# Which core's program stands behind the branch, and what is issued ahead of it, in an eight-core decoder block

**Profile.** How to read it: one execution, slowest core, us unless ns; L and a number is a source line. 1 busy time by engine, 2 the same in 40 slices (tenths; PEclk the granted TensorE clock), 3 DMA queues, 4 the chain that set the end, 5 groups by cost and what they waited for, 6 DMA issues and landing times.

```text
span 974.7 us, 17560 instructions; the slowest of 8 cores (957.3 to 974.7 us)
## 1 busy us (share of the span) xinstructions
PE 930.2 (95%) x5538; PEld 514.6 (53%) x5538; DVE 597.9 (61%) x1056; ACT 440.9 (45%) x830; POOL 171.2 (18%) x172
## 2 busy tenths in 40 slices
PE   1989999999999999999999999999999999999997
PEld 0445546555556664455554566666666554445444
DVE  4558677677668664445757888787788772111332
ACT  3445284867687842345563533333333331113443
POOL 2000000000000104000008283333333300421000
PEclk9999999999999999999999999999999999999999
DMA  6990605200000822367472341112222269200444
GB/s 147 235 223 1 130 1 83 48 1 1 1 1 2 155 63 44 98 162 187 137 182 62 65 70 34 34 39 45 44 45 44 45 123 241 77 1 22 166 168 147
DMA packets 36439, 82.29 MB, mean 84 GB/s; under 512 B 14491, under 2 KB 14491, under 8 KB 34419
## 3 DMA queue, kind: packets, MB, share of 16 engines
q0 software_dynamic: 7344, 33.03, 19.1%
q1 hardware_dynamic: 28860, 47.78, 16.2%
q10 hardware_dynamic: 135, 0.25, 0.1%
HBM read 93.57 MB, written 17.63 MB: 114 GB/s over the span
## 4 chain that ended last, share of the span: by engine, by line
PE 89%; DMA 3%; issue 3%; ACT 2%; DVE 2%; POOL 0%; POOLq 0%; DVEq 0%; ACTq 0%; SPq 0%
PE pf L1429 28%; PE pf L480 28%; PE pf L1589 16%; PE pf L1213 6%; PE pf L488 6%; PE pf L786 3%; DMA ring<-wall 2%; DMA ring<-xall 1%; PE pf L1065 0%; PE pf L1118 0%; PE pf L1067 0%; DVE arena_sb L1479 0%; PE pf L997 0%; PE pf L394 0%; PE pf L1022 0%
## 5 line engine op out<-in xcount | busy, mean ns | idle before, releaser
L480 PE MATMUL pf<-hT_sb,ring 128*128 128x384 bf16 (+2 forms) x1280 | 256.6, 349 | 6.4 <-DVE hT_sb L402 4.1
L480 PEld LDWEIGHTS pf<-hT_sb,ring 128*128 128x128 bf16 x1280 | 124.3, 99 | 112.9 <-issue 13.0
L1589 PE MATMUL pf<-ring,arena_sb 128*128 128x512 bf16 (+2 forms) x728 | 158.6, 373 | 0.0
L1429 PE MATMUL pf<-hT_sb,ring 128*128 128x180 bf16 (+2 forms) x864 | 143.4, 316 | 3.2 <-DVE arena_sb L1223 2.2
L4700 POOL DMA_DIRECT2D ring<-wall x51 | 27.8, 550 | 518.4 <-PE pf L480 225.3
L1589 PEld LDWEIGHTS pf<-ring,arena_sb 128*128 128x128 bf16 (+1 forms) x728 | 75.2, 105 | 77.7
L1429 PEld LDWEIGHTS pf<-hT_sb,ring 128*128 128x128 bf16 x864 | 79.0, 98 | 56.8 <-issue 4.4
L1429 PE MATMUL pf<-ring 128*128 128x512 bf16 (+2 forms) x480 | 84.3, 315 | 0.0
L480 PE MATMUL pf<-arena_sb,ring 128*128 128x512 bf16 (+2 forms) x320 | 70.8, 345 | 1.0 <-DVE U_sb L1054 0.9
L488 PE MATMUL pf<-ring,hT_sb 128*128 128x512 bf16 (+1 forms) x272 | 63.1, 379 | 0.0
L1429 PEld LDWEIGHTS pf<-ring 128*128 128x128 bf16 x480 | 43.7, 98 | 30.6 <-issue 1.6
(11 more groups left out here) (218 smaller groups left out, 1407.7 us busy)
## 6 DMA issues: line engine op xcount, KB each, us to landing
ring<-wall POOLq DMA_DIRECT2D x15, 1024.0 KB, 12.6
ring<-wall POOLq DMA_DIRECT2D x26, 512.0 KB, 7.1
ring<-xall SPq DMA_DIRECT2D x14, 512.0 KB, 7.8
arena_sb<-xall SPq DMA_DIRECT2D x14, 512.0 KB, 4.7
x1spill<-arena_sb SPq DMA_DIRECT2D x14, 512.0 KB, 3.2
hT_sb<-x1spill SPq DMA_DIRECT2D x14, 256.0 KB, 10.8
ring<-x1spill SPq DMA_DIRECT2D x14, 256.0 KB, 2.7
out<-ring SPq DMA_DIRECT2D x14, 256.0 KB, 2.4
```

Source lines behind the costliest of these rows:

```text
L480: i = E.e.matmul(v, lhsT=ring[:, o:o + 128], rhs=rhs[:, c, :], start=(c == 0), stop=(c == kc - 1))
L1429: i = E.e.matmul(v, lhsT=lhs[:, c * 128:(c + 1) * 128], rhs=rhs[:, c, :], start=(first and c == 0), stop=(c == 3), skip_group_check=True)
L1589: ins = E.e.matmul(self.ps(key)[0:CH, 0:w], lhsT=self.actv[c, b][:, o:o + CH], rhs=ring[:, z:z + w], start=(c == 0), stop=(c == 21))
```

**Timings so far.**

- median of three runs: 978.48 us
- profiled execution, its own time: 976.27 us
- span of the slowest core in it (core 6): 974.7 us
- spans of the even cores 0, 2, 4, 6: 966.5, 969.0, 969.3, 974.7 us
- spans of the odd cores 1, 3, 5, 7: 962.0, 957.6, 957.3, 959.2 us
- TensorE matmul busy, core 6: 930.2 us (95%)
- VectorE, ScalarE, GpSimd busy, core 6: 61%, 45%, 18%

**Task.**

```python
h = rmsnorm(x, norm_mix_g)
q, f, i, g, c_gate, b_gate, xb, gate_a, gate_b = split(h @ w_in)
y_a = hgrn2_mixer(q, f, i, g, lb, hg_norm_g) @ w_branch_a   # gated linear recurrence
y_b = short_conv_mixer(c_gate, b_gate, xb, conv_w) @ w_branch_b
x = x + (sigmoid(gate_a) * y_a + sigmoid(gate_b) * y_b) @ w_out
h2 = rmsnorm(x, norm_ffn_g)
x = x + (silu(h2 @ w_gate) * (h2 @ w_up)) @ w_down
return rmsnorm(x, norm_final_g)
```

**Modification.** The branch tests for even instead of odd, on all five engines, so the even program follows it directly and the odd program lies behind it. Row tiles 2 and 3 of x are issued in SyncE's lead, ahead of the branch. Quarters 0 and 1 of the first weight slab are issued in GpSimd's lead, after a wait for row tile 0; quarters 2 and 3 stay behind the branch. No arithmetic changes.

```diff
--- before.py
+++ after.py
@@ -4686,13 +4686,15 @@
         E.wait_ge(self.s("tri"), "z")
         E.e.affine_select(out=U, in_=U, pattern=[[-1, 128]], compare_op=ALU.not_equal, fill=1.0, base=0,
                           channel_multiplier=1).then_inc(self.s("tri").up("i"), 1)
-
-    def pool_load(self, E, i):
+        E.wait_ge(self.s("x0"), 0)
+        self.pool_load(E, 0, (0, 1))
+
+    def pool_load(self, E, i, quarters=None):
         nm = LOADS[self.odd][i]
         s, parts = self.slot[nm], slab_table()[nm]
         n = 4096 if len(parts) == 2 else parts[0][3] * parts[0][5]
         z = n // self.cuts[nm]
-        for q in range(self.cuts[nm]):
+        for q in quarters or range(self.cuts[nm]):
             if i < 2:
                 g = [[None, None, 0, 1], [1, 2, 3, 3]][i][q]
                 if g is not None:
@@ -4703,7 +4705,7 @@
     def pool(self, E):
         odd, NB = self.odd, self.NB
         W = self.mem["Wt"][:].rearrange("p h d -> p (h d)")[:, 0:128]
-        self.pool_load(E, 0)
+        self.pool_load(E, 0, (2, 3))
         E.e.memset(W, 1.0).then_inc(self.s("tri").up("o"), 1)
         E.wait_ge(self.s("tri"), "o")
         E.e.affine_select(out=W, in_=W, pattern=[[1, 128]], compare_op=ALU.is_ge, fill=0.0, base=0,
@@ -4771,12 +4773,13 @@
     def sp_lead(self, E):
         self.sp_x(E, 0)
         E.e.dma_start(out=self.mem["cst"][:], in_=self.mem["cst_d"]).then_inc(self.s("cst").up(0, 16), 16)
-        self.sp_x(E, 1)
+        for n in (1, 2, 3):
+            self.sp_x(E, n)
 
     def sp(self, E):
         NT, NB, BL = self.NT, self.NB, self.BL
         w0, w1 = (self.slot[nm] for nm in LOADS[self.odd][0:2])
-        for n in range(2, len(self.X)):
+        for n in range(4, len(self.X)):
             if n == 4:
                 E.wait_ge(self.s("x3"), 3)
             elif n == 5:
@@ -4865,26 +4868,26 @@
         @block.tensor
         def _(e):
             pid = e.partition_id()
-            with e.If(pid & 1):
+            with e.If((pid & 1) == 0):
+                even.pe(Queue(e))
+            with e.Else():
                 odd.pe(Queue(e))
-            with e.Else():
-                even.pe(Queue(e))
 
         @block.scalar
         def _(e):
             pid = e.partition_id()
-            with e.If(pid & 1):
+            with e.If((pid & 1) == 0):
+                even.act(Queue(e))
+            with e.Else():
                 odd.act(Queue(e))
-            with e.Else():
-                even.act(Queue(e))
 
         @block.vector
         def _(e):
             pid = e.partition_id()
-            with e.If(pid & 1):
+            with e.If((pid & 1) == 0):
+                even.dve(Queue(e))
+            with e.Else():
                 odd.dve(Queue(e))
-            with e.Else():
-                even.dve(Queue(e))
 
         @block.gpsimd
         def _(e):
@@ -4892,10 +4895,10 @@
             odd.pool_lead(lead)
             even.pool_lead(Queue(COUNT))
             pid = e.partition_id()
-            with e.If(pid & 1):
+            with e.If((pid & 1) == 0):
+                even.pool(Queue(e, lead.seen))
+            with e.Else():
                 odd.pool(Queue(e, lead.seen))
-            with e.Else():
-                even.pool(Queue(e, lead.seen))
 
         @block.sync
         def _(e):
@@ -4903,10 +4906,10 @@
             odd.sp_lead(lead)
             even.sp_lead(Queue(COUNT))
             pid = e.partition_id()
-            with e.If(pid & 1):
+            with e.If((pid & 1) == 0):
+                even.sp(Queue(e, lead.seen))
+            with e.Else():
                 odd.sp(Queue(e, lead.seen))
-            with e.Else():
-                even.sp(Queue(e, lead.seen))
     return nc
```

**Predicted.** It took the even cores' span to bound the kernel, with matmul busy 95% of the slowest core's span: 974.7 - 7 = 967.7, plus 1.6 beyond the span, about 969 us, between 963 and 977.

**Outcome.** Run time stayed within half a per cent, down by 0.32%.

The change takes 972.29 us (median of 20 runs, 970.84 to 976.44) against 974.83 us for the kernel before (20 runs beside them, 973.05 upward). The ratio is 0.9968, 95% interval [0.9958, 0.9978]: 2.5 us faster between the medians, about 3 us by the ratio, a third of one per cent. Executions in which one die ran slow, at a lower granted clock, are left out of the means, ratios and intervals here and of the medians of the experiments.

What follows compares the result with a forecast made beforehand.

Steps and rivals of the forecast that it cites:

- The end is set by the even cores: Whole span: slowest even core 974.7 us against slowest odd core 962.0; matmul time lost at the start carries to the end.
- The jump into the program costs some microseconds, and the swap hands it over: Kernel start: even cores, behind the branch, begin 6.3, 9.0 and 8.2 us later than odd ones, read as the jump's price.
- For the even cores I count 7 us: Even cores' opening: gain of 7 us, a little under 8.2 because overlapping transfers share queues and memory; 974.7 to 967.7.
- and softens it: two row tiles and two weight quarters more go out before the branch: Before the branch: the extra early transfers were claimed to soften the jump's price; no separate size given.
- The change hands that price from the even cores to the odd ones: Entry to the programs: the jump's price, read from differences of 6.3, 9.0 and 8.2 us, moves to the odd cores.
- For the odd cores I count 4: Odd cores' opening: loss of 4 us, at most about 8, since matmul already idled there for transfers; 962.0 to 966.
- The base of the sum, 974.7 us: Starting point of the sum: core 6's span in the profiled execution before the change, from which 7 us is subtracted.

**Why the prediction was right in direction and too large in size.**

Main cause of the measured outcome: the branch has a price at both ends of the program that it encloses, and the change exchanged the two between the even and the odd cores. The even cores, which set the end, no longer jump over the odd program to enter theirs, and start their second block of projections (that of the second four row tiles) 4.6 us earlier in the mean of the four. But they now jump past the odd program to leave: on core 0 the instruction behind SyncE's jump at 966.7 us comes at 969.3, 2.6 us later, and the last output transfer takes up to 1 us longer to land, so that from their last matmul to the end of the span the even cores take 10.1 us in the mean instead of 6.7. That gives 3.4 of the 4.6 us back. What is left is 1.2 us, as in the mean span of the even cores (970.5 to 969.3), and 0.32% by the ratio of the times (medians 974.83 and 972.29 us). That the two agree to a tenth is luck, since the starts come from one execution each: with the order of the programs swapped alone the same account gives 6.0 (opening) - 3.1 (close) = 2.9 us where the even spans fell by 1.7, so it is good to about 1 us.

The time of 972.29 us lies inside the forecast range of 963 to 977 us. So does that of the kernel before, 974.83 us: the range alone did not test the mechanism, and the terms below err in both directions.

- **The end is set by the even cores: right.** Before, their spans were 970.5 us in the mean and the odd ones' 959.1; after, 969.3 and 966.3. An even core was the slowest in 19 of 20 runs of the change. That the matmul engine carries a gain at the start on is right too: 4.6 us at the second block were 5.0 us near 500 us.

- **The jump into the program costs some microseconds, and the swap hands it over: right.** With the order of the programs swapped alone, even spans fell by 1.7 us and odd spans rose by 6.6. With the transfers moved ahead alone, even spans stayed (970.7 us) and the time did not move (ratio 0.9991, interval 0.9978 to 1.0005). So the swap accounts for the gain, and the earlier transfers for nothing that shows. The price itself is no constant: see below.

- **"For the even cores I count 7 us": mis-sized.** The term came from TensorE's second transposes (those of the second row tile), 8.2 us apart on an even and an odd core before. They moved by 4.9 us on core 6 (21.11 to 16.18) and 4.2 in the mean of the four even cores, and the second block started 1.9, 6.0, 4.0 and 6.7 us earlier, 4.6 in the mean. The seven was there at that point: with the order of the programs swapped alone the second transposes of the four even cores ran at 13.7 to 13.9 us, 7.0 us earlier in the mean. One microsecond was lost from there to the second block (6.0 us earlier); the rest went to the other half of the change.

- **"and softens it: two row tiles and two weight quarters more go out before the branch": the wrong sign.** The transfers put ahead of the branch delay it. SyncE's two loads of the core's number took 5.8 us instead of 2.8, GpSimd made its mask later, VectorE waited up to 3.3 us for it, and the second transposes of the even cores ran at 16.2 to 17.3 us instead of 13.7 to 13.9. By the second block 1.3 us of that was left (it starts at 45.5 us in the mean instead of 44.2), and in the time none that shows. Nor did it soften the jump of the odd cores: ScalarE began its work there at 7.8 to 9.1 us with the swap alone and at 11.2 to 13.2 with the whole change. Reading the core's number before the transfers brought the second transposes forward by 0.8 to 1.6 us and the time by none.

- **"The change hands that price from the even cores to the odd ones": the step that failed.** It knew the price of entering and not that of leaving. The program that follows the branch ends with a jump past the other one; the profile of the kernel before held that already, in a stretch of 3.0 to 3.4 us between the landing of the last output transfer and the end on every odd core, where the even cores had 0.4. After the change it is the even cores that have 2.9 to 3.1. That such a jump lands in the time was measured by adding a second one at the end of the changed kernel: the same stretch grew by 3 us on all eight cores, the median time from 972.29 to 975.64 us, and the mean span of the even cores by 2.2 us. Moving SyncE's last two waits behind the point where both programs meet hid its jump, and the stretch still was 2.1 to 3.2 us: ScalarE jumps as well, after the last transfer that it issues, and its last instruction then closes the span.

- **"For the odd cores I count 4": too small, without effect.** Their spans rose by 7.2 us. ScalarE of core 7 started 9.9 us later; their end got about 2.8 us shorter, the jump that they no longer take. At 966.3 us they stay 3 us under the even cores' mean.

- **The base of the sum, 974.7 us, was one core's time at a lower clock.** Core 6 had two stretches at the lower clock that core 4, with the same program, had not. Core 6 before, by stretches (span, matmul busy and count, granted clock, DMA share, GB/s):

```profile
50.00:60.00 10.00, 7.85 (x29) 0.83 1.02 274
520.00:535.00 15.00, 12.80 (x60) 0.89 0.12 33
```

Core 4 before, the same stretches:

```profile
50.00:60.00 10.00, 9.38 (x43) 1.00 1.02 283
520.00:535.00 15.00, 12.12 (x78) 1.00 0.20 41
```

A granted clock of 0.83 over 10 us and of 0.89 over 15 is 3.4 and 3.3 us at 1.2 instead of 2.4 GHz, at half speed some 3.4 us of work in all. Core 6 was 1.6 us behind core 4 at the second block (52.15 against 50.56) and 5.4 us behind at the end of the span. Over the 23 runs the slowest core before was 972.6 us in the mean, 2.1 us less than the base. With the three corrections the sum is 969.3 + 2.4 (opening) + 3.4 (close) - 2.1 (base) = 973.0 us, against 972.29 measured. The base erred the other way from the other two terms; that is luck, and part of why the forecast came as near as it did.

Open: why the opening gain differs so much between even cores (1.9 to 6.7 us), and why the last transfer lands later where a jump follows it. After the change all four even cores show the lower clock around 520 us in the profiled execution (0.87 over 520 to 530 us on core 0), before it core 6 alone. It is no mark of the change: in the profiled executions of the kernel with SyncE's waits moved and of the one with the second jump, which both contain the whole change, all four even cores hold 1.00 over 510 to 540 us, and with the transfers moved ahead alone three of them do not (0.94).

**What to carry to other kernels.**

Where cores run different programs behind one branch, count both jumps: the program behind pays at entry, the one in front pays at exit, where nothing is left to overlap it, and each engine that works to the end, here SyncE and ScalarE, pays it for itself. Read both from the trace before forecasting, the entry from the first instruction behind the branch, the exit from the last matmul to the end of the span, core by core. What is issued ahead of the branch can delay the branch, and with it every engine that waits for work behind it. And take the base of a sum from what the slowest cores share, not from one core of one execution whose clock row differs from its neighbours'.

**What the runs showed of the hardware.**

A branch is cheap and a jump is not. The compare-and-branch took 44 to 50 ns on SyncE wherever it stood; on the core that had to jump, the next instruction came 2.6 to 3.0 us later at the quiet end. (On TensorE the record of the branch itself holds the wait: 4.7 us on core 0 before, which jumps, 7.6 us on core 1 after, which jumps, 0.1 us where they fall through.) At the entry ScalarE's gap was 5.5 us on core 0 before (3.6 to 9.1), and 8.9 us on core 1 after the change (3.7 to 12.6), with more transfers issued ahead of it. The DMA view of the first 16 us shows what moves meanwhile on the queues for instructions. Core 6 before, which jumps (packets, MB, share of 16 engines):

```profile
q14 instruction: 8, 0.07, 1.9%
...
q8 instruction: 2, 0.03, 1.0%
```

Core 7 after, which jumps there:

```profile
q14 instruction: 7, 0.06, 2.2%
q8 instruction: 1, 0.02, 0.4%
```

Core 6 after the change and core 7 before it, which fall through, have no such packets in that window. The Trainium skill, in "Runtime: NRT & Kernel Launch", section "Instruction fetch mechanics", says that a taken branch whose target lies outside the current window of instructions forces a DMA fetch before execution goes on; the trace agrees, with these packets at the entry, and at the exit with five packets more between 966 and 971 us in core 6 after, where the jump leaves the gap of 2.6 us.

A load of a register from memory took longer the more transfers had been issued ahead of it: SyncE's load of the pointer to the core's number on core 0 took 0.9 us with none ahead (the core's number read first), 2.4 us behind two row tiles (the swap alone) and 4.4 us behind four (the whole change).
